# Two query chunks multiplied side by side, with the second chunk's low half made on GpSimd

## The chip, the cores and the metric

The program runs on one core of one Trainium2 chip. The metric is device time in microseconds (us) of one execution; lower is better. The kernel before was timed three times: 2042.55, 2037.83 and 2048.38 us, median 2042.55.

## What is computed

One layer of a decoder step for two groups that share weights: a prompt of 512 tokens and 8 sample sequences of 4 tokens, 544 columns in all, width 1024. What matters here is the middle of the layer, between the attention-like branch and the expert layer:

```
x  = x + g1 * (mixed @ w_out)
h2 = rmsnorm(x, norm2_g) * (1 + sc2) + sh2
q  = h2 @ w_query                       # 1024 -> 2048: 16 chunks of 128 columns
scores = q . sub_keys;  top 16 of 128   # per head and half, 16 score blocks
...                                     # choice of experts, their products, final norm
```

## The kernel before

Activations are kept with features on the 128 partitions: `x`, `h2`, `act_hi`, `act_lo` are 8 feature chunks of 544 columns each. Every product with a weight matrix is made in three passes of type fp32r: each operand is split into a high and a low part, and high x high, high x low and low x high are added in PSUM.

Weights come as a **stream of chunks**. A chunk is 128 output columns (128 partitions x 1024 values, 512 KB). Chunks alternate between two slots, and each goes through the same four steps:

- SyncE loads it into `w_raw` of its slot (`load_chunk`, L399 to L405), once the low half of the chunk two before is made, since that frees the buffer.
- ScalarE copies it into `w_hi` (`split_hi`, L407 to L410), once it has landed and the product of the chunk two before is done.
- VectorE subtracts and gets `w_lo` (`split_lo`, L412 to L415). In the query stage GpSimd does this in its place (`early_low`, L1895 to L1898).
- TensorE multiplies (`product`, L417 to L431): for each of 8 feature chunks, three passes, each in two halves of 272 columns, so 48 matmuls a chunk. It waits for `w_lo` and for the PSUM bank pair of its slot to have been read.

The 8 chunks of `w_out` have numbers 52 to 59, the 16 query chunks 60 to 75 (`C_QUERY` is 60). Chunk 60 has slot 0 and PSUM pair 0, chunk 61 slot 1 and PSUM pair 1, chunk 62 slot 0 again.

The program is written in **blocks**. Each engine has its own list of instructions in each block, in program order, and a block has an end, which all engines reach (L1532 in the profile) before any starts on the next block. The block that starts at L1532 ends in the middle of the query products:

- TensorE: after the `w_out` products come sums of squares (`square_sums`, L1649 to L1655), and then chunk 60's product, one feature chunk at a time, each behind a wait for that feature chunk's low part (L1665 to L1667).
- ScalarE: in the `w_out` loop it splits the next chunk (up to chunk 60) and squares `x` (L1701 to L1704). Then it makes the reciprocal root of the sums (L1706, L1709), the high part of `h2` (L1712 for the prompt, L1716 for the sample columns, which waits for GpSimd), and chunk 61's `split_hi` last (L1717).
- GpSimd: after its work for the sample states it makes the sample columns of `h2` in three operations (L1556, L1560) as soon as the reciprocal root is there.
- VectorE: `scaled` (L1825) and `low2` (L1835) for each of the 8 feature chunks in turn; the first `low2` is preceded by the low part of the sample columns (L1831). Chunk 61's `split_lo` is last (L1844).
- SyncE: has loaded chunk 61, stores the last sample states (L1573), and waits for the end of the block.

The next block starts at L1995:

- SyncE loads chunk 62 and what follows (L2029, L2030).
- TensorE multiplies chunk 61, then scores chunk 60 (`score(0)`, L2128 to L2137, which reads `qt`), then chunk 62, scores 61, and so on (L2140 to L2142).
- ScalarE, for each query chunk `k`, in this order: it waits for the product of `k`, splits chunk `k+2` (high half), and copies the product out of PSUM to `qt` (L2264 to L2270).

```
2265                    c = Chunk(C_QUERY + k)
2266                    done(act, c)
2267                    split_hi(act, c + 2)
2268                    act.wait_ge(sc_read, k + 1)
2269                    nc.scalar.activation(halves(qt[c.slot][:, 0:NT]), pp[c.slot][:, :, 0:HN],
```

- GpSimd makes the low halves from chunk 62 on (L1999, L2000), each followed by a small addition to `h2` (L2003).
- VectorE finds the top 16 of every score block (L2411 on).

Of the kernel before, what the change touches and what calls it, by code (L numbers as in the profile page):

```python
# [7 lines left out]
F32 = mybir.dt.float32  # L8
F32R = mybir.dt.float32r
U32 = mybir.dt.uint32  # L10
ALU = mybir.AluOpType
# [42 lines left out]
C_QUERY = C_OUT + KC  # L54
# [107 lines left out]
def build(nc, x_in, c_in, vec_in, cst_in, wba_in, ada_in, stream_in, v_in, urow_in, conv_in, pool_in, delta_in,  # L162
          wpool_in, keys_in, y_out, conv_out, delta_p_out, delta_s_out, pool_out):
    with ExitStack() as ctx:
        def sb(name, shape, dt=F32, stack=ctx):
            return stack.enter_context(nc.sbuf_tensor(name, shape, dt))
# [3 lines left out]
        def sem(name):  # L170
            assert name not in names
            names.add(name)
            lasting = name in LASTING
            s = nc.alloc_semaphore(name)
            if not lasting:
                phase_sems.append(s)
            return s

        def retire(pool, sems):


            nc.clear_and_free_semaphores(sems)
# [9 lines left out]
        w_raw = [sb(f"w_raw{s}", [P, D]) for s in range(2)]  # L192
        split_base = nc.sbuf_base
        w_hi = [sb(f"w_hi{s}", [P, D], F32R) for s in range(2)]
        w_lo = [sb(f"w_lo{s}", [P, D], F32R) for s in range(2)]
# [176 lines left out]
        w_hi_done = sem("w_hi_done")  # L372
        w_lo_done = sem("w_lo_done")
# [33 lines left out]
        def split_hi(act, k):  # L407
            act.wait_ge(w_landed[k.slot], 16 * k.turn + 16)
            act.wait_ge(pp_done[k.slot], k.turn + 1)
            nc.scalar.activation(w_hi[k.slot][:], w_raw[k.slot][:], ACT.Copy).then_inc(w_hi_done, 1)  # L410

        def split_lo(dve, k):  # L412
            dve.wait_ge(w_hi_done, k.n + 1)
            nc.vector.tensor_tensor(w_lo[k.slot][:], w_raw[k.slot][:], w_hi[k.slot][:].bitcast(F32),  # L414
                                    ALU.subtract).then_inc(w_lo_done, 1)  # L415

        def product(pe, k, part=range(KC)):  # L417

            s = k.slot
            if part[0] == 0:  # L420
                pe.wait_ge(w_lo_done, k.n + 1)
                pe.wait_ge(pp_read[s], k.turn + 1)
            for c in part:
                for w, a in ((w_hi[s], act_hi), (w_hi[s], act_lo), (w_lo[s], act_hi)):
                    for b in range(2):
                        last = nc.tensor.matmul(pp[s][:, b, 0:HN], w[:, c * P:(c + 1) * P],  # L426
                                                a[:, c, b * HN:(b + 1) * HN],
                                                start=(c == 0 and w is w_hi[s] and a is act_hi),
                                                stop=(c == KC - 1 and w is w_lo[s]))
            if part[-1] == KC - 1:  # L430
                last.then_inc(pp_done[s], 1)  # L431
# [1100 lines left out]
        with nc.Block() as block:  # L1532
            @block.gpsimd
            def _(pool):
                retire(pool, ended)
                nc.gpsimd.memset(k_m[:], 0.0).then_inc(s3["zero"], 1)
                nc.gpsimd.memset(qe_m[:], 0.0).then_inc(s3["zero"], 1)
                pool.wait_ge(s3["vnc"], 1)
                for g in range(SG):
                    nc.gpsimd.tensor_tensor(vn_m[:, g], vn4[:, g, :].unsqueeze(1).to_broadcast([P, NSEQ, P]),  # L1540
                                            c_("seqmask").unsqueeze(2).to_broadcast([P, NSEQ, P]),
                                            ALU.mult).then_inc(s3["vnm"], 1)
                pool.wait_ge(s3["ks"], 1)
                pool.wait_ge(s3["oq"], 1)
                pool.wait_ge(s3["egrow"], 1)
                for h in range(H):
                    last_g = eg4[:, h // GH, :].rearrange("p (h s t) -> p h s t", h=GH, s=NSEQ)[:, h % GH, :, LS - 1:LS]
                    nc.gpsimd.tensor_tensor(s_s[:, h], s_s[:, h], last_g.to_broadcast([P, NSEQ, P]),
                                            ALU.mult).then_inc(s3["sdec"], 1)

                pt = Steps(pool, p4_pool)
                cols = sample_cols(h2)
                own = [t[:, ks, 1:NG].unsqueeze(3).to_broadcast([P, KC, NSEQ, LS])
                       for t, ks in ((aff2, slice(0, KC)), (mod, slice(SH2, SH2 + KC)))]
                pool.wait_ge(rs2_done, 1)
                pt(nc.gpsimd.tensor_tensor(h2[:, :, TP:NT], x[:, :, TP:NT],  # L1556
                                           rstd2[:, TP:NT].unsqueeze(1).to_broadcast([P, KC, TS]), ALU.mult))
                for by, op in zip(own, (ALU.mult, ALU.add)):
                    pt.settle()
                    pt(nc.gpsimd.tensor_tensor(cols, cols, by, op))  # L1560
# [17 lines left out]
            def _(pe):  # L1578
# [85 lines left out]
                square_sums(KC - 1)  # L1664
                for c in range(KC):  # L1665
                    pe.wait_ge(h2_lo_done, c + 1)
                    product(pe, Chunk(C_QUERY), range(c, c + 1))  # L1667

            @block.scalar
            def _(act):  # L1670
                def copy(out, bank, wait, s):
                    act.wait_ge(s3[wait], 1)
                    nc.scalar.activation(out[:], group(bank), ACT.Copy).then_inc(s3[s], 1)

                def mix_hi(n):

                    ks = slice(2 * n, 2 * n + 2)
                    nc.scalar.activation(act_hi[:, ks, 0:TP], mixed[:, ks, 0:TP], ACT.Copy).then_inc(mix_hi_done, 1)

                mix_hi(0)  # L1680
                act.wait_ge(s3["dsub"], 1)
                nc.scalar.activation(decay4[:], decay4[:], ACT.Exp).then_inc(s3["dexp"], 1)
                nc.scalar.activation(eg4[:], group(b_grow), ACT.Exp).then_inc(s3["egrow"], 1)
                mix_hi(1)
                copy(ti4, b_tr, "tr", "ti")
                copy(ap4, b_a, "a", "ap")
                mix_hi(2)
                mix_hi(3)
                copy(vn4, b_vn, "vn", "vnc")
                act.wait_ge(s3["o"], 1)  # L1690
                act.wait_ge(s3["lm"], 1)
                for g in range(SG):
                    nc.scalar.activation(osq4[:, g, :], one_of(b_o[g], g), ACT.Square,
                                         accum_out=oss4[:, g:g + 1]).then_inc(s3["osq"], 1)
                act.wait_ge(s3["osq"], SG)
                nc.scalar.activation(oss4[:], oss4[:], ACT.Ln, bias=eps[:], scale=1.0 / P).then_inc(s3["oln"], 1)
                act.wait_ge(s3["oln"], 1)
                nc.scalar.activation(ors4[:], oss4[:], ACT.Exp, scale=-0.5).then_inc(s3["ors"], 1)
                act.wait_ge(s3["mix"], 1)
                nc.scalar.activation(act_hi[:, :, TP:NT], mixed[:, :, TP:NT], ACT.Copy).then_inc(mix_hi_done, 1)  # L1700
                for m in range(KC):  # L1701
                    split_hi(act, Chunk(C_OUT + m) + 1)
                    act.wait_ge(res_done, m + 1)
                    nc.scalar.activation(sq2[:, m, :], x[:, m, :], ACT.Square).then_inc(sq2_done, 1)  # L1704
                act.wait_ge(ss2_done, 1)
                nc.scalar.activation(halves(rstd2[:]), dd[:, 2:4, 0:HN], ACT.Ln, bias=eps[:],  # L1706
                                     scale=1.0 / D).then_inc(rt2_done, 1)
                act.wait_ge(rt2_done, 1)
                nc.scalar.activation(rstd2[:], rstd2[:], ACT.Exp, scale=-0.5).then_inc(rs2_done, 1)  # L1709
                for k in range(KC):  # L1710
                    act.wait_ge(h2_done, k + 1)
                    nc.scalar.activation(act_hi[:, k, 0:TP], h2[:, k, 0:TP], ACT.Identity,  # L1712
                                         bias=mod[:, SH2 + k, 0:1]).then_inc(h2_hi_done, 1)
                    if k == 0:
                        act.wait_ge(p4_pool, 3)
                        nc.scalar.activation(act_hi[:, :, TP:NT], h2[:, :, TP:NT], ACT.Copy).then_inc(h2_hi_s, 1)  # L1716
                split_hi(act, Chunk(C_QUERY) + 1)  # L1717

            @block.vector
            def _(dve):  # L1720
# [82 lines left out]
                for m in range(KC):  # L1803
                    k = Chunk(C_OUT + m)
# [35 lines left out]
                for k in range(KC):  # L1840
                    if k + 1 < KC:
                        scaled(k + 1)
                    low2(k)
                split_lo(dve, Chunk(C_QUERY) + 1)  # L1844

# [147 lines left out]
        with nc.Block() as block:  # L1995
# [131 lines left out]
            def _(pe):  # L2127
# [10 lines left out]

                pe.wait_ge(keys_ld, 16)
                for k in range(1, 2 * H):  # L2140
                    product(pe, Chunk(C_QUERY + k))
                    score(k - 1)  # L2142
                score(2 * H - 1)
                early_pieces(pe, E_QUERY * KC)
# [3 lines left out]
                for n, (kind, t) in enumerate(TURNS):  # L2148
                    for half in range(2):
# [3 lines left out]
                        for q in range(4):  # L2153
                            k = 4 * half + q
# [614 lines left out]
```

## Time and profile before

| | us |
|---|---|
| three runs | 2042.55, 2037.83, 2048.38 |
| median | 2042.55 |
| span of the profiled execution (first to last instruction) | 2047.7 |
| TensorE busy (matmuls) | 1925.9 (94%) |
| VectorE busy | 1532.2 (75%) |
| ScalarE busy | 837.2 (41%) |
| GpSimd busy | 736.2 (36%) |
| mean granted TensorE clock | 0.975 of full |

The page gives the profiled execution by its span, and no other time of its own. The span lies between the median and the highest of the three runs, 0.7 us under the latter. Times in the rows are us from the span's start. A timeline row gives start, length, engine, line and operation, then how many instructions are merged in it, and in brackets the idle time before it with what ended it. PE is TensorE, PEld its weight loads, DVE VectorE, ACT ScalarE, POOL GpSimd, and SPq the queue of DMAs that SyncE issues. A clock of 1.00 is 2.4 GHz and of 0.50 is 1.2 GHz.

### The profile page before, as it was taken

The numbers are of one execution on the slowest core, as the hardware profiler recorded it, in microseconds if no ns is written. First come the engines' busy times: TensorE is split into PE (matmuls) and PEld (weight loads), VectorE is DVE, ScalarE is ACT, GpSimd is POOL, SyncE is SP. The second block draws the span as 40 slices with busy tenths as digits, with TensorE's granted clock in tenths as the row PEclk, the third lists the DMA queues.
The fourth block names the chain that finished last, engine by engine and source line by source line (L and its number), as shares of the span: only waits on it lengthen the run. The fifth ranks groups of instructions, "written<-read, shape, count | busy, mean of one in ns | idle before, by whom it ended". The sixth has DMA issues, their size and how long they took to land.

```text
span 2047.7 us, 33886 instructions
## 1 busy us (share of the span) xinstructions
PE 1925.9 (94%) x12849; PEld 1740.7 (85%) x12849; DVE 1532.2 (75%) x3001; ACT 837.2 (41%) x1439; POOL 736.2 (36%) x571
## 2 busy tenths in 40 slices
PE   5999999999859899888889999999999999999997
PEld 3789999999748799788889889889898988898986
DVE  4476666666544578789986697878888888888888
ACT  3334344334222323579993333333333333333333
POOL 0010000000031233488981344444444545545463
PEclk8999999999879999899999999999999999999999
DMA  8712222222033222637668999999999999999974
GB/s 348 313 58 78 78 68 78 68 68 78 32 136 124 83 73 80 231 113 235 194 201 296 352 341 364 345 337 334 352 357 328 353 344 344 346 350 341 353 278 146
DMA packets 171663, 460.81 MB, mean 225 GB/s; under 512 B 15728, under 2 KB 72400, under 8 KB 168176
## 3 DMA queue, kind: packets, MB, share of 16 engines
q1 hardware_dynamic: 125424, 290.87, 40.3%
q0 software_dynamic: 46080, 167.79, 22.1%
q8 instruction: 103, 1.69, 0.3%
q14 instruction: 56, 0.46, 0.1%
HBM read 416.98 MB, written 41.62 MB: 224 GB/s over the span
## 4 chain that ended last, share of the span: by engine, by line
PE 55%; DVE 6%; POOL 2%; DMA 2%; issue 1%; ACT 1%; another core or an unknown queue 0%; DVEq 0%; SPq 0%; ACTq 0%
PE pp L2211 20%; PE dd L2224 17%; PE pp L2224 8%; PE pp L426 5%; PE pp L1880 3%; POOL hot_a L2018 2%; DVE hot_b L2440 1%; PE dd L2179 1%; DMA v_raw<-in_v 1%; DVE hot_a L2444 1%; PE dd L2134 1%; DMA gate_matrix<-gstage 1%; DVE w_lo L414 0%; DVE cand L2523 0%; DVE cand L2528 0%
## 5 line engine op out<-in xcount | busy, mean ns | idle before, releaser
L426 PE MATMUL pp<-act_hi,w_hi 128*128 128x272 f32 x1216 | 281.9, 314 | 19.8 <-DVE act_lo L1835 6.6
L410 ACT ACTIVATE w_hi<-w_raw 128x1024 fp32r<-128x1024 f32 x204 | 214.7, 1052 | 191.0 <-PE pp L426 145.7
L2211 PE MATMUL pp<-act_hi,w_hi 128*128 128x384 f32 x792 | 268.6, 339 | 1.7 <-DVE acc L2675 1.7
L2211 PE MATMUL pp<-act_lo,w_hi 128*128 128x384 f32 x792 | 266.9, 337 | 0.0
L2211 PE MATMUL pp<-act_hi,w_lo 128*128 128x384 f32 x792 | 266.2, 336 | 0.0
L426 PE MATMUL pp<-act_lo,w_hi 128*128 128x272 f32 x1216 | 254.8, 291 | 0.0
L426 PE MATMUL pp<-act_hi,w_lo 128*128 128x272 f32 x1216 | 254.7, 291 | 0.0
L414 DVE TENSOR_TENSOR w_lo<-w_raw,w_hi 128x1024 fp32r<-128x1024 f32 x178 | 219.3, 1232 | 29.7 <-ACT w_hi L410 29.6
L426 PEld LDWEIGHTS pp<-act_hi,w_hi 128*128 128x128 f32 x1216 | 193.6, 193 | 38.6 <-issue 17.1
L2377 ACT ACTIVATE co_hi<-cf 128x384 fp32r<-128x384 f32 x128 | 67.5, 527 | 348.6 <-PE pp L2224 308.0
L426 PEld LDWEIGHTS pp<-act_lo,w_hi 128*128 128x128 f32 x1216 | 195.4, 193 | 0.0
L426 PEld LDWEIGHTS pp<-act_hi,w_lo 128*128 128x128 f32 x1216 | 193.9, 192 | 0.0
L2667 DVE TENSOR_TENSOR v_lo<-v_raw,v_hi 128x1024 fp32r<-128x1024 f32 x128 | 156.6, 1223 | 39.2 <-ACT v_hi L2379 37.0
L1952 POOL DMA_INDIRECT x<-in_v,idx x80 | 138.4, 1730 | 122.7 <-DVE acc L2600 114.4
L2018 POOL TENSOR_SCALAR hot_a<-cst,gcols 128x128 f32<-128x128 f32 x144 | 176.3, 1235 | 13.7 <-PE dd L2179 12.1
L2224 PE MATMUL dd<-v_hi,co_hi 128*128 128x512 f32 x512 | 160.5, 394 | 6.1 <-DVE v_lo L2667 6.1
L1952 POOL DMA_INDIRECT x<-in_urow,idx x80 | 99.7, 1246 | 171.4 <-DVE junk L2592 156.7
L2224 PE MATMUL dd<-v_hi,co_lo 128*128 128x512 f32 x512 | 159.6, 393 | 0.0
L2224 PE MATMUL dd<-v_lo,co_hi 128*128 128x512 f32 x512 | 159.3, 392 | 0.0
L2211 PEld LDWEIGHTS pp<-act_hi,w_hi 128*128 128x128 f32 x792 | 148.8, 188 | 7.2 <-issue 3.5
L2385 ACT ACTIVATE ge<-pp 128x384 f32<-128x384 f32 x100 | 49.2, 492 | 253.1 <-PE pp L2211 247.2
L2211 PEld LDWEIGHTS pp<-act_lo,w_hi 128*128 128x128 f32 x792 | 148.8, 188 | 4.5
(378 smaller groups left out, 4134.2 us busy)
## 6 DMA issues: line engine op xcount, KB each, us to landing
w_raw<-in_stream SPq DMA_DIRECT2D x204, 512.0 KB
v_raw<-in_v SPq DMA_DIRECT2D x128, 512.0 KB
ada_w<-in_ada SPq DMA_DIRECT2D x24, 1024.0 KB, 11.6
gt<-gate_matrix SPq DMA_DIRECT2D x31, 768.0 KB
gate_matrix<-gstage SPq DMA_DIRECT2D x11, 2048.0 KB, 9.9
early<-cst SPq DMA_DIRECT2D x28, 192.0 KB, 3.9
cst<-early SPq DMA_DIRECT2D x28, 192.0 KB
s_s<-in_delta SPq DMA_DIRECT2D x8, 512.0 KB, 7.2
```

Source lines behind the costliest of these rows:

```text
L410: nc.scalar.activation(w_hi[k.slot][:], w_raw[k.slot][:], ACT.Copy).then_inc(w_hi_done, 1)
L414: nc.vector.tensor_tensor(w_lo[k.slot][:], w_raw[k.slot][:], w_hi[k.slot][:].bitcast(F32), ALU.subtract).then_inc(w_lo_done, 1)
L426: last = nc.tensor.matmul(pp[s][:, b, 0:HN], w[:, c * P:(c + 1) * P], a[:, c, b * HN:(b + 1) * HN], start=(c == 0 and w is w_hi[s] and a i ...
L1880: last = nc.tensor.matmul(pp[s][:, 0, 0:TD], w[:, c * P:(c + 1) * P], a[:, c, 0:TD], start=(c == 0 and w is w_hi[s] and a is act_hi), stop ...
L1952: nc.gpsimd.indirect_dma_start(out=ring[n % RING][:], out_offset=None, in_=tables[kind], in_offset=bass.IndirectOffsetOnAxis(ap=idx_of[whi ...
L2018: last = nc.gpsimd.tensor_scalar(hot_a[:, (q % HOTS) * 4 + o, :], iota, gcols[u % 2][:, 0, c:c + 1], gcols[u % 2][:, 2, c:c + 1], ALU.is_e ...
L2134: nc.tensor.matmul(dd[:, 2 * o, t * P:(t + 1) * P], qt[c.slot][:, t * P:(t + 1) * P], keys[:, k, :], start=True, stop=True)
L2211: last = nc.tensor.matmul(pp[s][:, 0, 0:TD], w[:, c * P:(c + 1) * P], a[:, c, 0:TD], start=(c == 0 and w is w_hi[s] and a is act_hi), stop ...
L2224: last = nc.tensor.matmul(accs[t][half], co[:, cols], v[:, half * 512:(half + 1) * 512], start=(b == 0 and co is co_hi[0] and v is v_hi[0] ...
L2377: nc.scalar.activation(co_hi[e % 2][:], cf[e % 2][:], ACT.Copy).then_inc(c_hi_done, 1)
L2385: nc.scalar.activation(ge[b % 2][:], pp[k.slot][:, 0, 0:TD], ACT.Gelu).then_inc(pp_read[k.slot], 1)
L2667: nc.vector.tensor_tensor(v_lo[e % 2][:], v_raw[e % 2][:], v_hi[e % 2][:].bitcast(F32), ALU.subtract).then_inc(v_lo_done, 1)
```

## The change

Chunk 61's product moves from the next block into this one, beside chunk 60's: for each feature chunk, 6 matmuls of chunk 60 are followed by 6 of chunk 61. Its `split_hi` moves up on ScalarE to just behind the `w_out` loop, and its low half moves from VectorE, where it was last in the block, to GpSimd, ahead of the three sample operations on `h2`. In the next block TensorE then starts with `score(0)`. SyncE's list is not touched.

```diff
@@ GpSimd @@
                                             ALU.mult).then_inc(s3["sdec"], 1)
 
+                k = Chunk(C_QUERY) + 1
+                pool.wait_ge(w_hi_done, k.n + 1)
+                nc.gpsimd.tensor_tensor(w_lo[k.slot][:], w_raw[k.slot][:], w_hi[k.slot][:].bitcast(F32),
+                                        ALU.subtract).then_inc(w_lo_done, 1)
+
                 pt = Steps(pool, p4_pool)
@@ TensorE @@
                 for c in range(KC):
                     pe.wait_ge(h2_lo_done, c + 1)
-                    product(pe, Chunk(C_QUERY), range(c, c + 1))
+                    for k in range(2):
+                        product(pe, Chunk(C_QUERY + k), range(c, c + 1))
@@ ScalarE @@
                     nc.scalar.activation(sq2[:, m, :], x[:, m, :], ACT.Square).then_inc(sq2_done, 1)
+                split_hi(act, Chunk(C_QUERY) + 1)
                 act.wait_ge(ss2_done, 1)
...
                         nc.scalar.activation(act_hi[:, :, TP:NT], h2[:, :, TP:NT], ACT.Copy).then_inc(h2_hi_s, 1)
-                split_hi(act, Chunk(C_QUERY) + 1)
@@ VectorE @@
                     low2(k)
-                split_lo(dve, Chunk(C_QUERY) + 1)
@@ TensorE, next block @@
                 for k in range(1, 2 * H):
-                    product(pe, Chunk(C_QUERY + k))
+                    if k > 1:
+                        product(pe, Chunk(C_QUERY + k))
                     score(k - 1)
```

## Rows read from the trace of the kernel before

**Rows 1.** The chain that ended last, from the block's start on: start, length, what.

```profile
690.99 0.19 issue
...
697.42 0.89 PE dd L2134 x8
...
698.65 6.21 PE pp L426 x48
```

**Rows 2.** Timeline of TensorE, sums of squares to the start of chunk 61.

```profile
672.37 2.18 PE L1652 MATMUL dd<-sq,cst 128*128 128x272 f32 x8
680.51 0.82 PE L426 MATMUL pp<-act_hi,w_hi 128*128 128x272 f32 x2 [5.96 <-DVE act_lo L1835]
...
685.60 0.41 PE L426 MATMUL pp<-act_hi,w_lo 128*128 128x272 f32 x2
...
690.02 0.41 PE L426 MATMUL pp<-act_hi,w_lo 128*128 128x272 f32 x2
691.18 0.49 PE L426 MATMUL pp<-act_hi,w_hi 128*128 128x272 f32 x2 [0.75 <-PEq L1532]
```

**Rows 3.** Waits of the queue that SyncE issues to: total, times, longest.

```profile
SPq L1532 <- PEq L1532: 13.0, 1, 13.0
```

**Rows 4.** Timeline of ScalarE, the last square to chunk 60's copy.

```profile
672.65 0.66 ACT L1704 ACTIVATE sq<-x 128x544 f32<-128x544 f32 x1 [6.57 <-DVE x L1819]
674.59 0.71 ACT L1706 ACTIVATE rstd<-dd,eps 128x544 f32<-128x544 f32 x1 [1.27 <-PE dd L1652]
...
678.92 0.42 ACT L1716 ACTIVATE act_hi<-h 128x256 fp32r<-128x256 f32 x1 [0.83 <-POOL h L1560]
...
694.41 1.06 ACT L410 ACTIVATE w_hi<-w_raw 128x1024 fp32r<-128x1024 f32 x1 [4.96 <-DMA w_raw<-in_stream]
695.38 0.61 ACT L2269 ACTIVATE qt<-pp 128x544 f32<-128x544 f32 x1
```

**Rows 5.** Timeline of GpSimd, sample columns of h2 and chunk 62's low half.

```profile
676.07 0.72 POOL L1556 TENSOR_TENSOR h<-x,rstd 128x256 f32<-128x256 f32 x1 [56.61 <-ACT rstd L1709]
...
677.92 0.97 POOL L1560 TENSOR_TENSOR h<-h,mod 128x256 f32<-128x256 f32 x1
695.55 2.38 POOL L1897 TENSOR_TENSOR w_lo<-w_raw,w_hi 128x1024 fp32r<-128x1024 f32 x1 [16.66 <-ACT w_hi L410]
```

**Rows 6.** Timeline of VectorE, first and last steps on h2, chunk 61's low half.

```profile
676.02 2.36 DVE L1825 SCALAR_TENSOR_TENSOR h<-x,aff,rstd 128x512 f32<-128x512 f32 x2 [2.25 <-ACT rstd L1709]
...
688.61 0.75 DVE L1835 SCALAR_TENSOR_TENSOR act_lo<-h,mod,act_hi 128x512 fp32r<-128x512 f32 x1 [0.20 <-ACT act_hi L1712]
689.49 1.23 DVE L414 TENSOR_TENSOR w_lo<-w_raw,w_hi 128x1024 fp32r<-128x1024 f32 x1
```

**Rows 7.** Line 1825 alone: durations (ns) min/median/max of its 8 instructions, first and last start.

```profile
L1825 DVE SCALAR_TENSOR_TENSOR h<-x,aff,rstd x8: 742/744/1314, 676.0 to 687.0; 128x512 f32<-128x512 f32 x8
```

**Rows 8.** Timeline of SyncE's DMAs, chunk 61's load and the next block's first loads.

```profile
665.63 0.34 SPq L405 DMA_DIRECT2D w_raw<-in_stream  x1
...
690.99 7.30 SPq L405 DMA_DIRECT2D w_raw<-in_stream  x3
```

**Rows 9.** Line 1573 (512 KB stores) between 670 and 680: issue to landing.

```profile
DMA to landing us min/median/max: 2.6/3.1/3.6
```

**Rows 10.** Windows of 1 us: busy of the engines, granted clock, DMA share, GB/s.

```profile
678.00:679.00 1.00, 0.00 (x0) 0.00 (x0) 0.39 (x1) 0.17 (x2) 0.89 (x1) 0.84 0.00 0
685.00:686.00 1.00, 1.00 (x7) 0.98 (x7) 1.00 (x3) 0.72 (x1) 0.00 (x0) 0.75 0.00 0
...
610.00:611.00 1.00, 1.00 (x9) 1.00 (x8) 0.18 (x1) 0.00 (x0) 1.00 (x1) 0.79 0.00 0
...
852.00:853.00 1.00, 1.00 (x5) 1.00 (x5) 0.96 (x3) 0.00 (x0) 0.00 (x0) 0.62 0.04 16
```

**Rows 11.** Timeline of TensorE, two other restarts after idle time.

```profile
607.38 0.82 PE L426 MATMUL pp<-act_hi,w_hi 128*128 128x272 f32 x2 [4.96 <-DVE act_lo L1724]
...
846.65 1.11 PE L2168 MATMUL dd<-cst,h_rep 128*128 128x128 f32 x4 [3.20 <-ACT xt L2300]
```

## The prediction

> **What bounds the kernel now.** I read the chain that ended last first. It goes back from the last instruction to 690.99 and stops there, at the first instruction of the block in which query chunk 61 is multiplied; from there TensorE multiplies, scores and multiplies without a gap [rows 1]. So whatever delays chunk 62's product, which starts at 698.65, delays all that follows; I found nothing later that has slack to give it back, since the chain has no branch that starts elsewhere.
>
> Then the timelines of the engines around that point. The reader is to see three things. First, TensorE ends the sums of squares at 674.55 (672.37 + 2.18) and is idle until 680.51, because h2 has to be made; chunk 60's product ends at 690.43 (690.02 + 0.41), and chunk 61's begins only at 691.18, behind the block's end [rows 2]. Second, the block's end holds SyncE: it waited 13.0 us for it [rows 3], and issues chunk 62's load at 690.99, the first thing in the new block, though chunk 61's was issued at 665.63 and chunk 62's buffer had long been free [rows 8]. The load lands when ScalarE's split of it starts, at 694.41, 3.42 us later [rows 4]. This was hidden: chunk 61's product kept TensorE busy until 697.4. Third, in ScalarE's order that split stands **ahead** of the copy of chunk 60's product to qt (695.38, ends 695.99) [rows 4], and without qt there is no score(0).
>
> Last, the granted clock. It falls during the idle stretch, at 678.7 (a window with mean 0.84), 4.1 us after TensorE's last matmul, and is back at 685.5 (mean 0.75), 5.0 us after the restart at 680.51 [rows 2, 10]. Two other restarts, at 607.38 and 846.65, were back at full clock 3.0 and 6.1 us later [rows 10, 11].
>
> **The change, part by part.** The sum is made on the profiled execution, span 2047.7, which is 5 us above the median 2042.55; the difference it gives is then put on the median.
>
> *Chunk 61's high half, moved up on ScalarE.* The last square ends at 673.31 and the next instruction starts at 674.59, held by the sums [rows 4]. A split takes 1.06, so it runs 673.31 to 674.37, inside this gap: nothing. Its cover has 0.22 to spare. Its data was issued at 665.63 [rows 8], so it is there.
>
> *Its low half, moved to GpSimd.* A GpSimd split starts 0.08 after ScalarE's ends and takes 2.38 [rows 4, 5]: 674.45 to 676.83. The three sample operations of h2 queue behind it; they now start at 676.07 [rows 5], so they start 0.8 late. Nothing covers that: ScalarE's L1716 waited 0.83 for the last of them [rows 4], VectorE's first low part waits for L1716, and TensorE waits for that. TensorE restarts at 681.3 in place of 680.51. What leaves VectorE, 1.23 at the end of the block [rows 6], is worth nothing more than the block's end (below).
>
> Here a rule can be weighed. The row first: the first two L1825, beside GpSimd's sample operations, took 2.36 together, where the median one takes 0.744; the longest took 1.314 [rows 6, 7]. GpSimd's operations ran on: 676.07 to 677.92 holds one of 0.72 and one as long as the last, 0.97, so 0.16 of gaps [rows 5]. So VectorE pays for being beside GpSimd, and I cost GpSimd's three operations as they stand. The Trainium skill, page "SBUF — State Buffer", in its description of the ports, says that VectorE and GpSimd share one port pair as an exclusive lock, and that the loser blocks for the whole instruction of the other; by that GpSimd too would block, and by this page the sum below would be a rival's, 1.5 more.
>
> *Two products side by side.* They are 96 matmuls. At low clock, 11 pairs took 680.51 to 685.60, 5.09 us [rows 2]; at full clock 48 take 6.21 [rows 1], so the other 74 take 9.57. Both end at 681.3 + 5.09 + 9.57 = 696.0. VectorE is never late: its last low part, ended at 689.36 before [rows 6], is due 0.8 later, and TensorE wants it only for its last 12 matmuls. Before, the second product ended at 697.42, so this part alone gains 1.4. Whether a change of PSUM pair and weights every 6 matmuls costs anything is not shown: nothing, or, by the 0.08 that the first pair after a wait is longer [rows 2], 1.2 for 15 changes. I take nothing, since pairs already change weights.
>
> *The block's end moves with it.* It ends with TensorE, at 696.0. SyncE came 0.56 after TensorE's end and 0.27 after VectorE's before [rows 2, 6, 8]; I take 0.4: chunk 62's load is issued at 696.4, not 690.99.
>
> *What is late next.* The load lands 3.42 later, at 699.8 (2.6 to 3.6 by the stores of the same size [rows 9], and I take chunk 62's own row). Split and copy to qt take 1.58 from there [rows 4]: 701.4. Only then can score(0) start; TensorE has been idle 5.4 us, since the product that covered this is done. Before, score(0) started at 697.42, so it is 4.0 late. Idle for 5.4 us, longer than the 4.1 after which the clock fell, TensorE restarts at half clock: the score, 1.23 before [rows 1], takes 2.46, to 703.9. GpSimd's low half of chunk 62 is ready 3.52 after the landing [rows 4, 5], at 703.3, so it doesn't hold. Chunk 62's product starts 5.25 late, at 703.9, and the clock is back at 701.4 + 5.0 = 706.4 (the restart at 680.51 is the nearest row, after as long an idle time); 2.5 us at half clock lose 1.25. Everything behind is then 6.5 late.
>
> **Sum:** +6.5 us, 2047.7 to 2054.2 for the profiled execution, 2049 on the median. Low end: GpSimd's split costs nothing (-0.8), the clock comes back after 3.0 in the first stretch (-1.0) and doesn't fall in the second (-1.85), landing in 2.6 (-0.8), block's end at 0.27 (-0.15): +1.9. High end: the changes of PSUM pair (+1.2), the clock after 6.1 twice (+1.1), block's end and landing at their highest (+0.4), GpSimd kept waiting by VectorE (+1.5, the third rival): +10.7.
>
> **The rivals.**
>
> *SyncE isn't held* (the block's end doesn't keep it from going on). Chunk 62's load would be long done; its split could start when chunk 60's product ends, 0.8 before 696.0, and its low half 3.52 later would stand at 698.7, the product at 698.75: no change, 2042.6. So even without the late load TensorE's gain of 1.4 isn't paid out, because both slots' chunks now end together and none is split ahead. For it: SyncE's own list has no wait that would hold that load. Against it: the 13.0 us [rows 3], so 0.08.
>
> *The clock stays low through chunk 62.* Place: score(0) and the product behind it. At half clock the product takes 12.42, so 6.21 are lost in place of 1.25: +11.5, 2054, which is slower by more than 0.5%. It decides from 9.9 us at half clock after 703.9, which is 12.4 after the restart. For it: the new idle time follows a stretch that was partly at half clock. Against it: the longest of the three restarts took 6.1. 0.08.
>
> *GpSimd blocks behind VectorE.* VectorE's first two L1825 each get the port ahead of a GpSimd sample operation, which waits 0.744 each time [rows 7]: TensorE restarts 1.5 later still, +8.0, 2050.5. Against it is VectorE's share of the delay [rows 7]. 0.12. That rule is the one of "SBUF — State Buffer" in the Trainium skill, named above.
>
> **How the numbers follow.** My forecast has 0.72, the rivals 0.08, 0.08 and 0.12. About 0.5%, 10.2 us, is what a measurement of this kernel can tell from no change; the three runs lie 10.5 apart, so a median of a few can move by some 4. The forecast's 6.5 is under it, but not by much: I give it 1 in 6 to be read as over 0.5%, the third rival 0.28, the low clock 0.6, the first rival next to none: 0.12 + 0.03 + 0.05, about 0.19. Faster needs the low end and a lucky median together: 0.03. The rest, 0.78, is within 0.5%. The range takes the sum's ends, 2044.5 to 2053, and the medians' spread on either side: 2041 to 2057.
>
> **What would show each step.** Right: TensorE's L426 in the h2 stage runs from about 681.3 to 696 without a wait after the clock is back; GpSimd's split ends near 676.8 and L1556 starts right behind it; the first load of chunk 62 is issued after TensorE's end, ScalarE's L410 waits for `w_raw` from in_stream and TensorE shows an idle stretch of over 5 us before L2134, ended by ScalarE's L2269, where there was none; L2134 merges at twice its length; the chain from there to the end keeps its length. Wrong: a load issued before TensorE ends, score(0) right behind the two products, or a restart of h2's product as early as now. If chunk 62's product starts as late as said and the whole is no later, then something behind has slack that the chain doesn't show.

## The result, and the profile after

The changed kernel takes 2048.69 us (median of 21 runs) against 2040.43 for the kernel before (21 runs): a ratio of **1.0036, 95% interval 1.0027 to 1.0045**, that is +7.3 us (5.5 to 9.2). This ratio is an estimate from all the runs and not the quotient of the two medians, which is 1.0040. The forecast was +6.5, within 0.5%.

The profiled execution of the changed kernel has a span of 2040.6, which is shorter than the 2047.7 of the one before. Two single executions can't be compared by their spans: from the first of the early products, which follow the query stage, to the loop over the experts, these two take 275.49 us (804.77 to 1080.26) and 265.63 us (807.57 to 1073.20), so what differs far behind the change hides it. A stage around the change can be compared. The stage here goes from the end of the sums of squares (674.55 before, 671.30 after: 669.12 + 2.18) to the start of chunk 63's product, the first that finds the usual rhythm again. Before it was 706.09 - 674.55 = 31.54; after it is 708.89 - 671.30 = 37.59: **+6.05**. Times below that begin with a plus sign and stand for a place are counted from the end of the sums. The end of the stage before, in the columns of [rows 1]:

```profile
704.86 0.89 PE dd L2134 x8
...
706.09 6.21 PE pp L426 x48
```

The timeline of TensorE after, in the columns of [rows 2], which it answers to:

```profile
669.12 2.18 PE L1657 MATMUL dd<-sq,cst 128*128 128x272 f32 x8
677.96 0.82 PE L426 MATMUL pp<-act_hi,w_hi 128*128 128x272 f32 x2 [6.67 <-DVE act_lo L1841]
...
682.20 0.41 PE L426 MATMUL pp<-act_hi,w_hi 128*128 128x272 f32 x2
...
691.75 0.41 PE L426 MATMUL pp<-act_hi,w_lo 128*128 128x272 f32 x2
697.79 2.04 PE L2139 MATMUL dd<-keys,qt 128*128 128x128 f32 x8 [5.63 <-ACT qt L2275]
```

Between 677.96 and 692.16 there is no idle time in brackets: both products run through, and end at +20.86, where chunk 61's alone ended at 697.42 - 674.55 = +22.87 before. Then TensorE is idle for 5.63, and what ends it is ScalarE's copy to qt. That wait is new.

SyncE's wait for the block's end and its DMAs, then ScalarE and GpSimd, the answers to [rows 3], [rows 8], [rows 4] and [rows 5]:

```profile
SPq L1532 <- PEq L1532: 17.7, 1, 17.7
```

```profile
692.44 19.23 SPq L405 DMA_DIRECT2D w_raw<-in_stream  x5
```

```profile
669.96 1.04 ACT L410 ACTIVATE w_hi<-w_raw 128x1024 fp32r<-128x1024 f32 x1
671.33 0.71 ACT L1713 ACTIVATE rstd<-dd,eps 128x544 f32<-128x544 f32 x1 [0.33 <-PE dd L1657]
...
676.37 0.42 ACT L1723 ACTIVATE act_hi<-h 128x256 fp32r<-128x256 f32 x1 [1.64 <-POOL h L1565]
...
696.13 1.06 ACT L410 ACTIVATE w_hi<-w_raw 128x1024 fp32r<-128x1024 f32 x1 [10.18 <-DMA w_raw<-in_stream]
697.09 0.61 ACT L2275 ACTIVATE qt<-pp 128x544 f32<-128x544 f32 x1
```

```profile
671.08 2.35 POOL L1553 TENSOR_TENSOR w_lo<-w_raw,w_hi 128x1024 fp32r<-128x1024 f32 x1 [54.84 <-ACT w_hi L410]
673.39 1.18 POOL L1561 TENSOR_TENSOR h<-x,rstd 128x256 f32<-128x256 f32 x1
674.64 0.97 POOL L1565 TENSOR_TENSOR h<-h,aff 128x256 f32<-128x256 f32 x1
675.69 0.64 POOL L1565 TENSOR_TENSOR h<-h,mod 128x256 f32<-128x256 f32 x1
```

SyncE waits 17.7 for the block's end, where it waited 13.0. Chunk 62's load is issued 0.28 after TensorE ends its products, and ScalarE's wait for it is 10.18 where it was 4.96. The sample operations of h2 follow right behind GpSimd's split, and ScalarE's wait for them is 1.64 where it was 0.83. The granted clock, in the columns of [rows 10]:

```profile
675.00:676.00 1.00, 0.00 (x0) 0.00 (x0) 0.11 (x1) 0.00 (x0) 0.92 (x2) 0.68 0.00 0
682.00:683.00 1.00, 1.00 (x9) 1.00 (x9) 1.00 (x2) 0.42 (x1) 0.00 (x0) 0.90 0.00 0
695.00:696.00 1.00, 0.00 (x0) 0.00 (x0) 0.00 (x0) 0.00 (x0) 0.00 (x0) 0.92 1.00 397
702.00:703.00 1.00, 1.00 (x8) 1.00 (x7) 0.91 (x8) 0.00 (x0) 1.00 (x2) 0.66 0.27 107
```

It falls to half (1.2 GHz) twice now: at 675.4, back at 682.2, and again at 695.8, back at 702.7. Before, it fell once in this stage. The chain that ended last shows what the second fall costs, in the columns of [rows 1]:

```profile
697.79 2.04 PE dd L2139 x8
699.84 0.57 PE dd L2141 x2
700.40 7.26 PE pp L426 x48
...
708.89 6.21 PE pp L426 x48
```

score(0) takes 2.61 (700.40 - 697.79) where it took 1.23, and chunk 62's product 7.26 where it took 6.21.

### The profile page after: what moved, and what is told of

It is laid out like the page before. It is cut to its first block, busy times and chain, and to the rows that moved or that the text cites. A ratio compares the mean times of both kernels' runs of the same rounds, so it can differ in the third digit from the quotient of the medians.

```text
span 2040.6 us, 33886 instructions
## 1 busy us (share of the span) xinstructions
PE 1916.6 (94%) x12849; PEld 1733.8 (85%) x12849; DVE 1535.0 (75%) x3000; ACT 836.8 (41%) x1439; POOL 734.6 (36%) x572
## 4 chain that ended last, share of the span: by engine, by line
PE 55%; DVE 4%; POOL 2%; DMA 2%; ACT 2%; issue 1%; DVEq 0%; ACTq 0%; SPq 0%; POOLq 0%
PE pp L2217 20%; PE dd L2230 17%; PE pp L2230 8%; PE pp L426 4%; PE pp L1885 3%; POOL hot_a L2023 2%; PE dd L2185 2%; DMA v_raw<-in_v 1%; PE dd L2139 1%; DVE hot_b L2446 1%; DMA w_raw<-in_stream 1%; DMA gate_matrix<-gstage 0%; POOL w_lo L1902 0%; DVE hot_a L2450 0%; ACT hot_a L2329 0%
```

## The experiments

The theory: the block's end holds SyncE, so chunk 62's load starts only when both products are done, and nothing covers it; the rest is the second fall of the clock and GpSimd's split ahead of h2. The rivals: that the block's end or the products side by side cost time by themselves, that the moved splits do, or that the slow score has another cause. In the table, "against before" is the stage less 31.54. The whole is given as the ratio to the kernel before, which ran beside each, and in us as what the ratio adds to or takes from 2040. A stage comes from one execution; the one kernel that was profiled twice, the last, gave 29.99 and 30.18.

| kernel | stage, us | against before | whole, ratio (interval) | whole, us |
|---|---|---|---|---|
| changed | 37.59 | +6.05 | 1.0036 (1.0027 to 1.0045) | +7.3 |
| changed, load early | 33.67 | +2.13 | 1.0012 (0.9999 to 1.0024) | +2.4 |
| before, load early | 31.56 | +0.02 | 0.9998 (0.9986 to 1.0010) | -0.4 |
| only the splits moved | 31.97 | +0.43 | 1.0001 (0.9990 to 1.0013) | +0.2 |
| changed, split on VectorE | 37.43 | +5.89 | 1.0026 (1.0016 to 1.0036) | +5.3 |
| changed, 18 matmuls more | 38.36 | +6.82 | 1.0043 (1.0030 to 1.0056) | +8.8 |
| changed, 10 matmuls more | 35.88 | +4.34 | 1.0019 (1.0009 to 1.0029) | +3.9 |
| rearranged | 30.78 | -0.76 | 1.0011 (1.0001 to 1.0021) | +2.2 |
| rearranged, scores in order | 30.70 | -0.84 | 1.0008 (0.9998 to 1.0018) | +1.6 |
| rearranged, low half on VectorE | 30.64 | -0.90 | 1.0017 (1.0006 to 1.0028) | +3.5 |
| all in time | 29.99 | -1.55 | 0.9987 (0.9975 to 0.9998) | -2.7 |
| all in time, again | 30.18 | -1.36 | 0.9994 (0.9984 to 1.0005) | -1.2 |

**The load early, in the changed kernel.** SyncE gets one more load in the earlier block, and one less in the next:

```diff
                         n_out[0] += 1
+                load_chunk(sp, Chunk(C_QUERY + 2))
                 sp.wait_ge(out_st, 16 * n_out[0])
...
-                for k in range(2, 2 * H + 4):
+                for k in range(3, 2 * H + 4):
                     load_chunk(sp, Chunk(C_QUERY + k))
```

> The changed kernel, with chunk 62's load issued by SyncE in the earlier block, behind chunk 61's. Measure: from the end of the sums of squares to the start of chunk 63's product (31.5 us in the kernel before, 37.6 in the changed one). Theory (the late load costs 5): the split of chunk 62 starts at the block's start, so score(0) starts 1.6 us later, at full clock since the idle time is about 2 us, and chunk 62's product 3.6 us behind the block's start, bound by GpSimd's low half: 32.2 us, +0.7 against before, the whole 0.9973 of the changed kernel and 1.0003 of before. Rival (the block's end itself, or the products side by side, cost the time): 36 or more, and the whole stays at 1.003 of before.

Measured: stage 33.67, +2.13; the whole 1.0012. Of the 6.05, 3.92 go with this one line. The waits and the product in this kernel's timeline of TensorE:

```profile
694.79 1.13 PE L2140 MATMUL dd<-keys,qt 128*128 128x128 f32 x8 [2.04 <-ACT qt L2276]
695.85 0.41 PE L2142 MATMUL dd<-keys,qt 128*32 128x128 f32 x2
696.66 0.82 PE L426 MATMUL pp<-act_hi,w_hi 128*128 128x272 f32 x2 [0.40 <-POOL w_lo L1903]
```

The idle time is 2.04 instead of 5.63, and chunk 62's product then waits 0.40 for GpSimd, as expected. The stage is still 1.5 longer than expected, and this is the clock. Its windows

```profile
696.00:697.00 1.00, 0.60 (x3) 0.34 (x2) 0.00 (x0) 0.73 (x1) 0.93 (x2) 0.71 0.00 0
...
699.00:700.00 1.00, 1.00 (x7) 1.00 (x6) 0.85 (x8) 0.00 (x0) 1.00 (x2) 0.59 0.38 152
```

show it at half from 696.4 to 699.8, though TensorE had worked on score(0) between the two waits, and the product takes 7.70 in the chain, 1.49 more than at full clock. The expectation had the clock at full.

**The load early, in the kernel before.** The same edit.

> The kernel before, with only chunk 62's load issued in the earlier block. Theory (the load was hidden behind chunk 61's product): ScalarE's split of chunk 62 starts 3.4 us earlier and nothing on TensorE moves, 31.5 us from the sums to chunk 63's product, whole 1.000 of before. Rival (the load held the kernel before too): up to 0.7 us shorter, GpSimd's low half being what chunk 62's product waits for.

```profile
691.48 1.06 ACT L410 ACTIVATE w_hi<-w_raw 128x1024 fp32r<-128x1024 f32 x1 [1.63 <-PEq L1532]
```

Measured: stage 31.56, whole 0.9998. The split of chunk 62 starts with the block and nothing on TensorE moves. The load was hidden before; it is the change that uncovers it.

**Only the splits moved.** Chunk 61's product goes back to the next block; what stays is ScalarE's and GpSimd's part.

```diff
-                    for k in range(2):
-                        product(pe, Chunk(C_QUERY + k), range(c, c + 1))
+                    product(pe, Chunk(C_QUERY), range(c, c + 1))
...
-                    if k > 1:
-                        product(pe, Chunk(C_QUERY + k))
+                    product(pe, Chunk(C_QUERY + k))
```

> The changed kernel with chunk 61's product back in the next block, so that only the two splits are moved. Theory: TensorE restarts on h2 6.7 us after the sums, as in the changed kernel (6.0 before), but VectorE's low half no longer ends the block, so the block ends 0.4 later than before: 31.9 to 32.0 us from the sums to chunk 63's product, whole 1.0002 of before. Rival (the moved splits are the loss): 34 us or more, 1.002 or more.

```profile
680.22 0.82 PE L426 MATMUL pp<-act_hi,w_hi 128*128 128x272 f32 x2 [6.67 <-DVE act_lo L1840]
...
690.61 0.49 PE L426 MATMUL pp<-act_hi,w_hi 128*128 128x272 f32 x2 [0.47 <-PEq L1532]
```

Measured: restart at +6.66 as in the changed kernel, stage +0.43, whole 1.0001. Of the late start of 0.70, 0.28 comes back where VectorE no longer ends the block: TensorE waits 0.47 there, where it waited 0.75 [rows 2]. So the moved splits alone cost 0.4 of the stage, too little to be seen in the whole.

**Chunk 61's low half on VectorE.** GpSimd's three new statements go, and VectorE makes the split ahead of its wait for the root:

```diff
                     new_state(m)
+                split_lo(dve, Chunk(C_QUERY) + 1)
                 dve.wait_ge(rs2_done, 1)
```

> The changed kernel with chunk 61's low half made by VectorE, ahead of its wait for the reciprocal root, in place of GpSimd. Theory: VectorE is idle there for 2.2 us and the split takes 1.23, so TensorE restarts 6.0 us after the sums as before, 0.7 earlier than in the changed kernel, and all behind is 0.7 earlier: 36.9 us from the sums to chunk 63's product, whole 1.0026 to 1.003 of before. Rival (VectorE's split ends after the reciprocal root and holds h2): no gain, 37.6 or more.

```profile
680.00:681.00 1.00, 0.00 (x0) 0.00 (x0) 0.03 (x1) 0.48 (x2) 0.49 (x1) 0.65 0.00 0
687.00:688.00 1.00, 1.00 (x10) 1.00 (x9) 1.00 (x3) 0.45 (x1) 0.00 (x0) 0.94 0.00 0
```

Measured: restart at +5.96, so the 0.70 was indeed GpSimd's; but the stage is only 0.16 shorter than in the changed kernel, not 0.70. The clock did not come back earlier with TensorE's restart: it was back at 687.1, or +11.0, and in the changed kernel at +10.9. So the 0.70 was worked off at half clock, which is worth half of it, and the products end 0.35 earlier; chunk 62's product then takes 7.44 instead of 7.26, since the second return came no earlier either, at +31.5 where it was +31.4.

**The clock held.** 18 and then 10 fp32 matmuls go ahead of score(0) in the next block, where TensorE was idle; they write PSUM banks that score(1) overwrites.

```diff
                 pe.wait_ge(keys_ld, 16)
+                for n in range(18):
+                    nc.tensor.matmul(dd[:, 2 + n % 2, 0:HN], ones, x[:, n % KC, 0:HN], start=True, stop=True)
```

> The changed kernel with 18 more fp32 matmuls of 128x272 on TensorE at the start of the next block, ahead of score(0), into PSUM banks that nothing reads until score(1) overwrites them (0.27 us each, 4.9 us in all, where TensorE was idle for 5.6). Theory (the clock's fall costs 1.75 of the 6): the clock stays at 1.00, score(0) takes 1.2 in place of 2.6, chunk 62's product waits for GpSimd's low half and takes 6.2 in place of 7.3: 35.8 us from the sums to chunk 63's product (37.6 in the changed kernel), whole 0.9991 of the changed kernel. Rival (score and product are slow for another reason than the clock): 37.6 or, by the matmuls' overhang, more.

Measured: each matmul is two rows of 0.24 in the trace, so the 18 took 8.49, not 4.9, and ran on past the copy to qt: stage 38.36. The score took 1.2 and the product 6.20, but the matmuls that ran on took more than that gave. With 10 instead of 18:

> As the run with 18 more matmuls, but with 10 (each is two passes of 0.24 us, so 4.7 us in all instead of 8.5). Theory: they end before qt is copied, the clock is 1.00 at score(0), chunk 62's product waits for GpSimd's low half and takes 6.2: 35.8 to 35.9 us from the sums to chunk 63's product, 1.75 less than in the changed kernel, whole 0.9991 of it (1.0027 of before). Rival (the slow score and product aren't the clock's): 37.6, whole 1.0036 of before.

```profile
692.98 4.82 PE L2146 MATMUL dd<-x,cst 128*128 128x272 f32 x20 [0.32 <-PEq L1532]
698.25 1.16 PE L2139 MATMUL dd<-keys,qt 128*128 128x128 f32 x8 [0.45 <-ACT qt L2277]
699.34 0.41 PE L2141 MATMUL dd<-keys,qt 128*32 128x128 f32 x2
700.17 0.52 PE L426 MATMUL pp<-act_hi,w_hi 128*128 128x272 f32 x2 [0.43 <-POOL w_lo L1902]
```

```profile
698.00:699.00 1.00, 0.75 (x6) 0.76 (x7) 0.00 (x0) 1.00 (x2) 1.00 (x1) 1.00 0.00 0
```

Measured: stage 35.88, as expected to 0.1, 1.71 below the changed kernel; whole 1.0019. The clock is 1.00 at score(0). Work that nobody needs makes the stage shorter, and by the ratios the whole too (+3.9 where it was +7.3, with intervals that just overlap), since the idle time behind the late load is what lets the clock fall. The product now waits 0.43 for GpSimd's low half, which is the end of the chain from the load.

**Rearranged.** Chunk 62's load and both its halves in the earlier block, chunk 61's low half on VectorE as above, chunk 61's product 4 feature chunks behind chunk 60's, and chunk 62's product ahead of score(0) and score(1). TensorE's part of the edit, against the kernel before:

```diff
                     product(pe, Chunk(C_QUERY), range(c, c + 1))
+                    if c >= 4:
+                        product(pe, Chunk(C_QUERY + 1), range(c - 4, c - 4 + 1))
+                for c in range(KC - 4, KC):
+                    product(pe, Chunk(C_QUERY + 1), range(c, c + 1))
...
-                for k in range(1, 2 * H):
+                for k in range(2, 2 * H):
                     product(pe, Chunk(C_QUERY + k))
-                    score(k - 1)
+                    for n in range(0 if k == 2 else k - 1, k):
+                        score(n)
```

> Chunk 62's load, its high half and its low half (GpSimd, behind the sample columns) all in the earlier block; chunk 61's low half on VectorE ahead of the reciprocal root; chunk 61's product 4 feature chunks behind chunk 60's; in the next block chunk 62's product first, then score(0) and score(1). Theory: nothing late is left, TensorE restarts 6.0 us after the sums, ends both products 14.2 later, and starts chunk 62's about 1 us behind that, when qt of chunk 60 is copied: 29.9 us from the sums to chunk 63's product, 1.6 less than before, whole 0.9992 of before. Rival (the gain of products side by side is lost again to a wait at the block's start): 31.5 or more, no gain.

Measured: stage 30.78, 0.76 below before and 0.9 above what was expected. Both products end at +20.68, expected at +20.2, and chunk 62's product then waits 1.19 for the copy to qt, expected to be about 1. But the whole is 1.0011, above before. Two more kernels asked where the gain went. One puts score(0) first again:

> The rearranged kernel with the scores in the changed kernel's order, score(0) ahead of chunk 62's product. Theory (only the stage counts): 30.4 to 30.5 us from the sums to chunk 63's product, 1.0 less than before, whole 0.9995 of before. Rival (score(0) behind chunk 62's product made VectorE's top 16 late and cost the rearranged kernel some 3 us later on): same stage, and the whole 1.5 to 3 us below the rearranged kernel's, which had 1.0011.

Measured: stage 30.70, whole 1.0008, so the order of the scores doesn't explain it. The other makes chunk 62's low half on VectorE:

> The rearranged kernel with chunk 62's low half on VectorE in place of GpSimd, and nothing else of the kernel in which all is in time (the copy to qt stays at the block's start). Stage by theory 30.6 to 30.8 us from the sums to chunk 63's product, 0.8 less than before. The two kernels with that low half on GpSimd had 1.0011 and 1.0008 though their stages were 0.8 shorter. If GpSimd's part is what costs them 2 to 3 us behind the query stage, the whole is 0.9996 of before here and the stretch from the early products to the loop some 266 us; if not, the whole is 1.0008 or more and that stretch 269 to 270.

Measured: stage 30.64, whole 1.0017, so GpSimd's low half doesn't either. The traces have one candidate. In all three kernels TensorE has a wait of 2.96 for GpSimd, 365 us behind the sums, in the stage that builds the gate matrix; in the rearranged kernel's timeline of TensorE:

```profile
1033.37 0.34 PE L1890 MATMUL pp<-act_hi,w_hi 128*128 128x384 f32 x1
...
1038.57 1.13 PE L2191 MATMUL dd<-hot_b,hot_a 128*128 128x128 f32 x8 [2.96 <-POOL hot_a L2029]
...
1040.42 0.52 PE L1890 MATMUL pp<-act_hi,w_hi 128*128 128x384 f32 x1
```

The clock falls behind it (the same matmul takes 0.52 where it took 0.34). None of the other ten executions has such a wait there. The stretch from the early products to the loop over the experts takes 269.5 to 270.0 in the three, and 266.5 in both executions of the kernel below. But in the seven other edited kernels it takes 265.2 to 268.7, and 275.5 in the kernel before, so single executions differ there by more than the wait. That the wait is what makes the three slower is argued, not shown, and why GpSimd is late at that place stays open.

**All in time.** The rearranged kernel, with chunk 62's low half on VectorE and the copy of chunk 60's product to qt in the earlier block too. Parts of the edit, against the kernel before:

```diff
-                split_hi(act, Chunk(C_QUERY) + 1)
+                k = Chunk(C_QUERY)
+                split_hi(act, k + 2)
+                nc.scalar.activation(halves(qt[k.slot][:, 0:NT]), pp[k.slot][:, :, 0:HN],
+                                     ACT.Copy).then_inc(pp_read[k.slot], 1)
...
                     low2(k)
-                split_lo(dve, Chunk(C_QUERY) + 1)
+                split_lo(dve, Chunk(C_QUERY) + 2)
...
-                for k in range(2 * H):
+                for k in range(1, 2 * H):
                     c = Chunk(C_QUERY + k)
```

> As the rearranged kernel, but chunk 62's low half on VectorE and the copy of chunk 60's product to qt also in the earlier block, so that TensorE starts chunk 62's product with the block. Theory (what is late sets the time, and now nothing is): 30.0 us from the sums to chunk 63's product, 1.5 less than before, whole 0.9993 of before. Rival (something behind the query stage takes the gain back, as in the rearranged kernel, whose stage was 0.8 shorter and whose whole was 1.0011): whole 1.0005 or more.

```profile
678.38 0.82 PE L426 MATMUL pp<-act_hi,w_hi 128*128 128x272 f32 x2 [5.96 <-DVE act_lo L1845]
693.49 0.49 PE L426 MATMUL pp<-act_hi,w_hi 128*128 128x272 f32 x2 [0.47 <-PEq L1532]
```

Measured: stage 29.99, whole 0.9987 (0.9975 to 0.9998). The only waits left on TensorE are the one for h2 and 0.47 at the block's end; chunk 62's product begins at +21.1, where it began, behind score(0), at +24.1 before. The same kernel once more:

> The kernel in which all is in time once more, beside the run above on one chip. Theory: stage 30.0 us, whole 0.9993 of before or, as in its first runs, 0.9987. Rival (its first result was chance): 1.000 or more.

Measured: stage 30.18, whole 0.9994 (0.9984 to 1.0005). The two together put it 1 to 3 us below before, at the edge of what can be told; against the changed kernel it is some 8 to 10 us faster. So products side by side do gain 1.4 to 1.6 of the stage, about what the prediction gave that part alone, once nothing that they uncover is late.

## Why the prediction was right

*The moved splits.* ScalarE's split ran inside the gap before the sums (0.33 of wait left). GpSimd's made TensorE restart 0.70 late; predicted 0.8. The third rival's 1.5 isn't there: GpSimd's three sample operations took 2.94 in all, against 2.82 before [rows 5], and VectorE's two beside them 2.35, against 2.36 [rows 6]:

```profile
672.77 2.35 DVE L1831 SCALAR_TENSOR_TENSOR h<-x,aff,rstd 128x512 f32<-128x512 f32 x2 [2.24 <-ACT rstd L1716]
```

But the prediction read the rows before as if VectorE alone paid for the two running together, and GpSimd pays as well. The last of its three operations took 0.64 here, where VectorE's two had ended at 675.12, and 0.97 before, where they ran until 678.38; the first took 1.18 here, and 0.72 before. ScalarE, which waits for the last, starts 0.68 behind its start here and 1.00 before. The rows before held this cost already, so costing the three as they stood gave the right sum. On the rule that the prediction named from the Trainium skill, page "SBUF — State Buffer": both engines' operations are longer beside each other here, and whether the loser waits for the whole of the other's instruction, as the page says, these sums can't tell.

*Side by side.* Predicted end at 696.0 - 674.55 = +21.45, measured +20.86. The step that was off is the clock's return. The prediction let it move with the restart, 5.0 behind it; it was back 4.2 behind it, and counted from the sums at +10.90, where it was +10.95 before (685.5 - 674.55), so 9 pairs and not 11 ran at half clock. Changes of PSUM pair cost nothing that shows: at full clock each pair starts 0.24 to 0.26 after the one before it, at a change as elsewhere.

*The block's end and the load.* Predicted 0.4 to the issue and 3.42 to the split; measured 0.28 and 3.69 (696.13 - 692.44). The early-load runs show that this is the main term: 3.92 of the 6.05, and none of it before the change.

*score(0) and the clock.* Predicted 2.46 for the score and 1.25 lost in chunk 62's product; measured 2.61 and 1.05. The run with 10 matmuls more shows what the second fall costs by itself, 1.71, where the low end of the range took 1.85 for it. It is less than 1.38 + 1.05 = 2.43, since without the fall GpSimd's low half is what comes last.

*The sum.* +6.5 predicted for the stage, +6.05 measured; the whole, +7.3, has an interval (5.5 to 9.2) that holds both. The terms are not as close as the sum: the products ended 0.59 sooner than predicted and chunk 62's product lost 0.20 less, the load took 0.27 more and the score 0.15 more, and these partly cancel. That the median was forecast as 2049 and came out as 2048.69 is luck: the median before, 2042.55 of three runs, is 2040.43 of 21, and the two medians now lie 8.3 apart. That SyncE isn't held is refuted by its wait of 17.7 and the issue at 692.44; that the clock stays low through chunk 62's product, by its return at 702.7, 4.9 after the restart. One premise holds only in part: that nothing behind the query stage takes a shift back or adds to it. For the other runs the whole agrees with the stage within its interval; for the three rearranged ones it lies 2.4 to 4.4 above it.

## What to carry to other kernels

A product that runs ahead of its place was also the cover of what came behind it: before moving it, look which load, split or copy ran under it, and move those first. A load that sits behind a barrier in its queue is late by as much as the barrier moves, however free its buffer is; one line that issues it earlier gave back 3.9 of 6.05 us. And an idle stretch on TensorE can cost more than its length: here the one of 5.63 cost 1.71 more, because what followed ran at half clock until 4.9 after the restart.

## What the runs showed that was not expected

- The clock fell in the early-load run though TensorE's idle stretches were only 2.04 and 0.40, with a score of 1.5 between them; the fall came 3.7 after the products' end (692.75 to 696.4). In the stretches that were idle throughout it came after 4.1 (the h2 stage) and 3.7 (the changed kernel's new gap).
- The clock's return in the h2 stage did not follow TensorE's restart. In twelve of the thirteen executions it came between +10.85 and +11.65, whether TensorE restarted at +5.96 or at +6.66 (at +12.7 in the run with only the splits moved). So an earlier restart there meant more work at half clock, and where the return fell moved the stage by tenths of a us, as much as moving a split did.
- An fp32 matmul of 128x272 shows as two rows of 0.24 us at full clock; reading one row as one matmul made the first count of added matmuls nearly twice what was wanted.
- In three kernels whose stage was 0.8 to 0.9 shorter than before, a wait of 2.96 appeared 365 us later, at one place; the other kernels didn't have it.
